# A trunk kernel: value products two pairs ahead of the scores, two pairs scored beside the output projection, another plan for the weight places

## The chip, the cores and the metric

One Trainium2 chip, 8 NeuronCores, each running the same program on its own data, with nothing sent between them. The metric is the device time in microseconds (us) of the slowest core. Engines: TensorE (PE), VectorE (DVE), ScalarE (ACT), GpSimd (POOL), and SyncE (SP), which here only issues DMAs.

## The reference

Two layers on 528 tokens (16 meta tokens and 512) of width 1024. Layer 0: half-step SwiGLU (width 2816), an attention mixer, half-step SwiGLU. Layer 1: the same with a pooling mixer. The attention mixer has eight stick-breaking heads and eight forgetting (FoX) heads of 64; below, a pair is one head of each kind.

```python
z = einsum(qa, ka) * scale
log_not = where(strict, log_sigmoid(-z), 0.0)
rest = cumsum(log_not, reverse=True) - log_not
a_w = where(strict, exp(log_sigmoid(z) + rest), 0.0)
p = softmax(where(causal, einsum(qb, kb) * scale + c_q - c_k, -inf))
y = concat([a_w @ va, p @ vb]) @ w_out
```

## The kernel before

Core c computes its own 64 tokens (and 16 before them for the pooling). The first SwiGLU, the keys and the values are made for all tokens of the prefix, the rest for 80 tokens. To keep float32 accuracy, each weight unit is split into a high part w_hi (ACT, L1014) and a low part w_lo (DVE, L1325), and a product takes three matmuls a tile. The split weights stand in a ring of RING = 4 units, so the split of a unit waits until PE has finished the unit four splits earlier.

The weights are a stream of 300 units of 512 KB (128 x 1024), used in order: keys 68 to 75 (from K_AT), queries 76 to 83 (Q_AT), values 84 to 91 (V_AT), output projection 92 to 99 (O_AT; 92, 93 and 94 are split, 95 to 99 used raw), the second and third SwiGLU from 100 and 166, the pool weights 232 and 233, the last SwiGLU from 234. A place (slot) holds one unit. There are 32: nine `raw` (0 to 8), six `freed_raw` (9 to 14), eight `more_raw` (15 to 22, free when the last value product is done, since its input stands there) and nine `kv_raw` (23 to 31, where keys and values stand; place 23 + j is free when pair KV_LAST[j] is weighed, which is pair 0, 1, 2, 3, 4, 5, 6, 7, 7). A table made ahead of time (L171 to L182) gives each unit the place with the earliest due time, the lower number first where they tie. SP runs through the units in order: `fetch(u)` (its DMA is L467) waits for the place's last user (its low split, or PE's use of it where it isn't split) or for the stage that frees it. It waits at one unit before it looks at the next.

In the attention the queues of PE, ACT and DVE are written out by hand. PE: `values(i)` (48 matmuls; L702 for the first two of eight tiles, L515 for the rest), `turn_values(i)` (5 transposes, L717), `pair_scores(m)` (8 matmuls L743 and 4 of L749), `turn_probs(m, h)` (5 transposes each, L759), `weigh_values(m)` (20 small matmuls, L773), `project(m)` (L797). ACT: abs, exp, ln of the stick scores (L1169, L1173, L1177), exponent of the FoX scores (L1185), stick weights (L1181), copies of turned probabilities (L1194, L1195), copy of a weighed output (L1200). DVE: scaling of a value product (L1543), masks (L1556), maximum (L1581), copies of turned values (L1561, L1562), sum (L1569), scan (L1571) and difference (L1573) of the stick scores, normalisation (L1586, L1588).

There is one PSUM place for stick scores and one for FoX scores: `pair_scores(m)` waits for the difference (stick_read) and the FoX exponent (fox_read) of the pair ahead. The weighed output stands in the rest of a bank of the FoX scores, so `weigh_values` waits for fox_read, and the next scores for o_ready, the copy of the output.

Before, step i on PE is values(i), with weigh_values(i - 2) in its middle, then pair_scores(i), turn_values(i), turn_probs(i - 1). `before_result_of(u)` stands in the queues of ACT and DVE for the splits whose ring place is free once the unit ahead of u is done.

Of the kernel before, what the change touches and what calls it, by code (L numbers as in the profile page):

```python
# [18 lines left out]
F32 = mybir.dt.float32  # L19
# [170 lines left out]
def trunk(nc, xT, weights, w_fg, b_fg, pad, gains_d, pool_scale, g_final, consts_d, out):  # L190
    ctx = ExitStack()
    with ctx:
# [27 lines left out]
        o_all = sb("o_all", [P, DK, Q], F32, outs)  # L220
        outs.close()
# [9 lines left out]
        e_buf = sb("e_buf", [Q, T], F32, mixing)  # L231
        cum = sb("cum", [Q, T], F32, mixing)
        probs = [sb(f"probs{i}", [Q, T], F32, mixing) for i in range(2)]
        o_hi = sb("o_hi", [P, O_SPLIT, Q], F32R, mixing)
        o_lo = sb("o_lo", [P, O_SPLIT, Q], F32R, mixing)
        sb("mixing_gap", [P, T - 2 * O_SPLIT * Q], F32, mixing)
# [173 lines left out]
        def value_pair(i):  # L410
            return psum[2 if i == 1 else 0][:, :, 0:HALF]
# [89 lines left out]
        def _(pe):  # L501
# [185 lines left out]
            def values(i):  # L687
# [3 lines left out]
                if i == 0:  # L691
                    pe.wait_ge(drained, drained_by(Q_AT - 1))
                elif i > 1:
                    pe.wait_ge(v_tail, i)
                whi, wlo = ring_of(step_of(u))
                for e in (1, 0):
                    if e == 0 and i > 1:
                        pe.wait_ge(v_ready, i)
                    for k in range(2):
                        blk = slice(k * P, (k + 1) * P)  # L700
                        for w, a in ((whi, x_hi), (whi, x_lo), (wlo, x_hi)):
                            nc.tensor.matmul(psum[2 if i == 1 else 0][:, e, 0:HALF], w[:, blk],  # L702
                                             a[:, k, e * HALF:(e + 1) * HALF],
                                             start=(k == 0 and w is whi and a is x_hi), stop=False)
                for k in range(2, DK):
                    if i == 0 and k == DK // 2:
                        turn_queries()
                    if i >= 2 and k == 5:
                        weigh_values(i - 2)
                    in_step(u, 2 if i == 1 else 0, k)  # L710

            def turn_values(i):
                pe.wait_ge(drained, drained_by(Q_AT - 1) + i + 1)
                if i == 1:
                    pe.wait_ge(v_ready, 1)
                for j, (k0, kn) in enumerate(KEYS):
                    mm = nc.tensor.transpose(psum[0][0:kn, j // 4, j % 4 * P:(j % 4 + 1) * P], v_t[:, k0:k0 + kn], ident)  # L717
                mm.then_inc(v_turned, 1)

            def turn_queries():  # L720
# [5 lines left out]
                mm.then_inc(q_turned, 1)  # L726

            def pair_scores(m):
# [8 lines left out]
                if m >= 2:  # L737
                    pe.wait_ge(o_ready, m - 1)
# [15 lines left out]
            def turn_probs(m, h):  # L754
                pe.wait_ge(probs_ready if h else weights_ready, m + 1)
                if m >= 1:
                    pe.wait_ge(pt_out[h], m)
                for j, (k0, kn) in enumerate(KEYS):
                    mm = nc.tensor.transpose(turned_probs(h)[0:kn, j, :], probs[h][:, k0:k0 + kn], ident[0:Q, 0:Q])  # L759
                mm.then_inc(p_turned[h], 1)  # L760

            def weigh_values(m):
# [234 lines left out]
        def _(act):  # L997
# [167 lines left out]
            def stick_abs(m):  # L1165
                act.wait_ge(stick_masked, m + 1)
                if m >= 1:
                    act.wait_ge(weights_ready, m)
                nc.scalar.activation(two(e_buf[:, :]), scores(0), ACT.Abs).then_inc(abs_done, 1)  # L1169

            def stick_exp(m):
                act.wait_ge(abs_done, m + 1)
                nc.scalar.activation(e_buf[:, :], e_buf[:, :], ACT.Exp, scale=-1.0).then_inc(exp_done, 1)  # L1173

            def stick_ln(m):
                act.wait_ge(exp_done, m + 1)
                nc.scalar.activation(e_buf[:, :], e_buf[:, :], ACT.Ln, bias=1.0).then_inc(ln_done, 1)  # L1177

            def stick_weights(m):
                act.wait_ge(stick_read, m + 1)  # L1180
                nc.scalar.activation(probs[0][:, :], e_buf[:, :], ACT.Exp).then_inc(weights_ready, 1)  # L1181

            def fox_exp(m):
                act.wait_ge(max_done, m + 1)
                nc.scalar.activation(two(probs[1][:, :]), scores(1), ACT.Exp, bias=stats[:, m % 2, 0:1],  # L1185
# [129 lines left out]
        def _(dve):  # L1315
# [242 lines left out]
            def values_out(i):  # L1558
                dve.wait_ge(v_turned, i + 1)
                kn = KEYS[-1][1]  # L1560
                nc.vector.tensor_copy(v_of(i)[0:kn, 4, :], psum[0][0:kn, 1, 0:P]).then_inc(v_tail, 1)  # L1561
                nc.vector.tensor_copy(v_of(i)[:, 0:4, :], psum[0][0:KTILE, 0, :].rearrange("p (j c) -> p j c", j=4))\  # L1562
                  .then_inc(v_ready, 1)

            def sticks(m):

                e = e_buf[:, :]
                dve.wait_ge(ln_done, m + 1)
                nc.vector.scalar_tensor_tensor(two(e), scores(0), 0.0, two(e), ALU.max, ALU.add).then_inc(sp_done, 1)  # L1569
                dve.wait_ge(sp_done, m + 1)  # L1570
                nc.vector.tensor_tensor_scan(cum[:, :], ones_tok, e, 0.0, ALU.mult, ALU.add).then_inc(cum_done, 1)  # L1571
                dve.wait_ge(cum_done, m + 1)
                nc.vector.tensor_tensor(two(e), scores(0), two(cum[:, :]), ALU.subtract).then_inc(stick_read, 1)  # L1573
# [10 lines left out]
            def fox_probs(m):  # L1584
# [3 lines left out]
                nc.vector.tensor_scalar(probs[1][:, :], probs[1][:, :], stats[:, m % 2, 2:3], None, ALU.mult)\  # L1588
# [268 lines left out]
```

## Time and profile before

| what | value |
|---|---|
| median of 3 runs | 844.24 us |
| time of the profiled execution | 842.27 us |
| its span, slowest core | 840.4 us (cores: 837.3 to 840.4) |
| mean granted TensorE clock of a core | 0.983 to 0.992 |
| busy PE, DVE, ACT | 801.4, 558.3, 434.0 us |
| HBM read | 159.4 MB, 190 GB/s over the span |

The span runs from the first to the last instruction of a core; the execution's time holds 1.9 us more. Busy time is a union of intervals, and its share of the span mixes stages with different limits.

### The profile page before, as it was taken

The numbers are of one execution on the slowest core, as the hardware profiler recorded it, in microseconds if no ns is written. First come the engines' busy times: TensorE is split into PE (matmuls) and PEld (weight loads), VectorE is DVE, ScalarE is ACT, GpSimd is POOL, SyncE is SP. The second block draws the span as 40 slices with busy tenths as digits, with TensorE's granted clock in tenths as the row PEclk, the third lists the DMA queues.
The fourth block names the chain that finished last, engine by engine and source line by source line (L and its number), as shares of the span: only waits on it lengthen the run. The fifth ranks groups of instructions, "written<-read, shape, count | busy, mean of one in ns | idle before, by whom it ended". The sixth has DMA issues, their size and how long they took to land.

```text
span 840.4 us, 13730 instructions; the slowest of 8 cores (837.3 to 840.4 us)
## 1 busy us (share of the span) xinstructions
PE 801.4 (95%) x5475; PEld 648.4 (77%) x5475; DVE 558.3 (66%) x789; ACT 434.0 (52%) x704; POOL 4.8 (1%) x14
## 2 busy tenths in 40 slices
PE   7889999999999999999999999999999999999765
PEld 4789999999999999999997888656665666642111
DVE  3989953598863589665536777679998999931001
ACT  4556641266651266554225555578888888820001
POOL 0000000000000000000000000000000000000000
PEclk8899999999999999999999999999999999999999
DMA  8513353133342132483227232699999999999995
GB/s 252 196 51 101 101 152 101 51 101 102 101 151 95 32 100 80 126 275 101 75 79 238 73 114 102 212 338 323 334 329 320 342 332 326 335 316 340 316 341 185
DMA packets 45054, 160.54 MB, mean 191 GB/s; under 512 B 5280, under 2 KB 5664, under 8 KB 44992
## 3 DMA queue, kind: packets, MB, share of 16 engines
q1 hardware_dynamic: 44512, 158.95, 58.1%
q8 instruction: 43, 0.70, 0.3%
q0 software_dynamic: 320, 0.60, 0.3%
q14 instruction: 19, 0.16, 0.1%
q10 hardware_dynamic: 160, 0.13, 0.0%
HBM read 159.40 MB, written 0.26 MB: 190 GB/s over the span
## 4 chain that ended last, share of the span: by engine, by line
PE 83%; DMA 8%; DVE 5%; ACT 2%; issue 1%; SPq 0%; DVEq 0%; ACTq 0%
PE pair L600 23%; PE pair L643 15%; PE pair L848 14%; PE pair L515 10%; DMA kv_raw<-weights 7%; PE pair L872 7%; PE pair L953 2%; PE pair L797 2%; PE pair L702 2%; DVE w_lo L1325 1%; PE pair L682 1%; DMA h<-xT 1%; PE pair L743 1%; PE pair L773 1%; PE pair L974 1%
## 5 line engine op out<-in xcount | busy, mean ns | idle before, releaser
L1014 ACT ACTIVATE w_hi<-raw 128x512 fp32r<-128x512 f32 (+2 forms) x222 | 169.5, 778 | 114.6 <-PE pair L643 69.5
L1325 DVE TENSOR_TENSOR w_lo<-raw,w_hi 128x512 fp32r<-128x512 f32 (+2 forms) x222 | 191.7, 875 | 34.9 <-ACT w_hi L1014 32.0
L600 PE MATMUL pair<-xs_hi,w_hi 128*128 128x264 f32 x560 | 158.8, 284 | 3.0 <-ACT pair L1070 2.0
L600 PE MATMUL pair<-xs_lo,w_hi 128*128 128x264 f32 x560 | 159.5, 285 | 0.0
L600 PE MATMUL pair<-xs_hi,w_lo 128*128 128x264 f32 x560 | 158.8, 284 | 0.0
L600 PEld LDWEIGHTS pair<-xs_hi,w_hi 128*128 128x128 f32 x560 | 105.5, 188 | 3.5 <-DVE w_lo L1325 2.6
L600 PEld LDWEIGHTS pair<-xs_hi,w_lo 128*128 128x128 f32 x560 | 105.4, 188 | 0.0
L600 PEld LDWEIGHTS pair<-xs_lo,w_hi 128*128 128x128 f32 x560 | 105.1, 188 | 0.0
L643 PE MATMUL pair<-hid_hi,w_hi 128*128 128x264 f32 x352 | 71.7, 285 | 0.0
L643 PE MATMUL pair<-hid_lo,w_hi 128*128 128x264 f32 x352 | 71.5, 285 | 0.0
L643 PE MATMUL pair<-hid_hi,w_lo 128*128 128x264 f32 x352 | 71.2, 283 | 0.0
L848 PE MATMUL pair<-w_hi,px_hi 128*80 128x512 f32 x176 | 55.6, 397 | 1.6 <-DVE w_lo L1325 0.6
L643 PEld LDWEIGHTS pair<-hid_hi,w_lo 128*128 128x128 f32 x352 | 54.7, 189 | 0.0
L643 PEld LDWEIGHTS pair<-hid_lo,w_hi 128*128 128x128 f32 x352 | 54.6, 188 | 0.0
L848 PE MATMUL pair<-w_lo,px_hi 128*80 128x512 f32 x176 | 54.6, 391 | 0.0
L848 PE MATMUL pair<-w_hi,px_lo 128*80 128x512 f32 x176 | 54.5, 391 | 0.0
L643 PEld LDWEIGHTS pair<-hid_hi,w_hi 128*128 128x128 f32 x352 | 54.4, 189 | 0.0
L1495 DVE SCALAR_TENSOR_TENSOR h<-pair,h 128x528 f32<-128x528 f32 x24 | 17.0, 708 | 53.1 <-PE pair L643 53.1
L1325 DVE TENSOR_TENSOR w_lo<-freed_raw,w_hi 128x1024 fp32r<-128x1024 f32 x37 | 44.9, 1218 | 10.5 <-ACT w_hi L1014 9.9
L515 PE MATMUL pair<-x_hi,w_hi 128*128 128x264 f32 x224 | 46.7, 289 | 0.8 <-issue 0.8
L1014 ACT ACTIVATE w_hi<-freed_raw 128x1024 fp32r<-128x1024 f32 x37 | 39.0, 1058 | 16.3 <-PE pair L515 14.7
L1325 DVE TENSOR_TENSOR w_lo<-kv_raw,w_hi 128x1024 fp32r<-128x1024 f32 x36 | 43.9, 1223 | 3.8 <-ACT w_hi L1014 2.4
(247 smaller groups left out, 1360.3 us busy)
## 6 DMA issues: line engine op xcount, KB each, us to landing
raw<-weights SPq DMA_DIRECT2D x137, 512.0 KB, 6.8
kv_raw<-weights SPq DMA_DIRECT2D x56, 512.0 KB, 18.8
freed_raw<-weights SPq DMA_DIRECT2D x51, 512.0 KB, 18.0
more_raw<-weights SPq DMA_DIRECT2D x48, 512.0 KB, 19.2
raw<-weights SPq DMA_DIRECT2D x8, 384.0 KB, 4.0
h<-xT SPq DMA_DIRECT2D x3, 528.0 KB, 7.3
h<-xT SPq DMA_DIRECT2D x2, 264.0 KB, 9.1
consts<-constants SPq DMA_DIRECT2D x1, 304.0 KB, 12.5
```

The source lines that it names most:

```text
L515: mm = nc.tensor.matmul(psum[at][:, e, 0:HALF], w[:, blk], a[:, k, e * HALF:(e + 1) * HALF], start=(k == 0 and w is whi and a is x_hi), st ...
L600: mm = nc.tensor.matmul(to, w[:, blk], a[:, j, k, :], start=j < 2 and k == i == 0, stop=k == DK // 2 - 1 and i == 2, skip_group_check=True)
L643: mm = nc.tensor.matmul(psum[m % 4][:, e, 0:HALF], w[:, blk], a[:, l, e * HALF:(e + 1) * HALF], start=(l == 0 and w is whi and a is hid_hi ...
L682: mm = nc.tensor.matmul(psum[2][0:Q, e, :], a[:, k, 0:Q], w[:, e * 512:(e + 1) * 512], start=(k == 0 and a is x_hi and w is whi), stop=(k ...
L702: nc.tensor.matmul(psum[2 if i == 1 else 0][:, e, 0:HALF], w[:, blk], a[:, k, e * HALF:(e + 1) * HALF], start=(k == 0 and w is whi and a i ...
L797: mm = nc.tensor.matmul(psum[0][0:Q, e, :], a, w[:, at], start=m == i == 0, stop=m == DK - 1)
L848: mm = nc.tensor.matmul(psum[1][0:n, c % 2, :], a[:, k, 0:n], w[:, at], start=(k == 0 and a is px_hi and w is whi), stop=(k == DK - 1 and ...
L872: mm = nc.tensor.matmul(psum[0][0:n, e, :], a[:, c % 2, t, 0:n], w[:, at], start=(begin and a is ph_hi and w is whi), stop=(end and w is wlo))
L953: mm = nc.tensor.matmul(psum[1][t * OWN:(t + 1) * OWN, c % 2, 0:wide], x_last[:, k % 4, k // 4 * OWN:(k // 4 + 1) * OWN], w[:, (2 * kk + t ...
L1014: nc.scalar.activation(ring_of(step)[0][:, 0:source.shape[-1]], source, ACT.Copy).then_inc(hi_ready, 1)
L1325: nc.vector.tensor_tensor(lo[:, 0:n_cols], source, hi[:, 0:n_cols], ALU.subtract).then_inc(lo_ready, 1)
L1495: nc.vector.scalar_tensor_tensor(two(h[:, m, :]), pair(m % 4), 0.5, two(h[:, m, :]), ALU.mult, ALU.add)\
```

## The change

Scores of pair m (0 to 5) come inside value product m + 2, turnings of values inside the next product (0 to 3) or behind their own (4 to 7), turnings of probabilities (1 to 4) behind product m + 3, weighing m (0 to 3) behind product m + 4. Pairs 6 and 7 are scored after the last value product, the latter between projections. e_buf, which now holds the stick weights too, and fox_buf are two deep. o_hi and o_lo move to another part of SBUF. The first four value products alternate between PSUM pairs 0 and 2. On DVE the stick sum of pair m comes behind the scaling of product m + 2, and the scan behind the copies of those values.

The plan of places takes other due times: by the ring where a unit is split (`let_go`), without RING for the six and the eight places, and by a table of when each pair is weighed for the kv places. With it unit 105, 106 and 107 take places 11, 12 and 13; units 108, 110 and 112 the kv places 23, 24 and 25; 109 and 111 places 14 and 6; unit 113 takes place 4 (last user: unit 100), units 114 to 121 places 15 to 22, unit 122 place 26, unit 123 place 5 (last user 101), unit 124 place 8 (last user 102). Before, units 105, 107, 109, 111 and 113 took places 23 to 27, units 106, 108, 110 and 112 places 11 to 14, unit 114 place 1 (last user 94), and units 115 to 122 places 15 to 22.

The core of the diff; left out are the accesses renamed to the two-deep buffers, and the values' waits, which go by the bank that each product writes (`probs(m, 0)` is e_buf[m % 2]).

```diff
-def split_when(pair):
-    return V_AT + pair + 2 + RING if pair < DK - 2 else O_AT + 3 * (pair - DK + 2) + 2 + RING
-
-
+def let_go(u):
+
+    if O_AT + O_SPLIT <= u < O_AT + DK or u >= POOL_AT:
+        return u + 1
+    before = FOLLOWS[low_count(u) - 1]
+    return STEPS[before][0] + 1 if before >= 0 else 0
+
+
+VALUE_IN = (0, 2, 0, 2, 0, 0, 0, 0)
+WEIGHED_AFTER = (V_AT + 4, V_AT + 5, V_AT + 6, V_AT + 7, O_AT + 1, O_AT + 3, O_AT + 5, O_AT + 6)
 SLOT, TAKEN, LAST = [], [], []
 _free = [(0, s) for s in range(RAW)]
-_free += [(K_AT - DK + RING, RAW + s) for s in range(FREED)]
-_free += [(V_AT + DK - 1 + RING, RAW + FREED + s) for s in range(MORE)]
-_free += [(split_when(KV_LAST[j]), RAW + FREED + MORE + j) for j in range(KV)]
+_free += [(K_AT - DK, RAW + s) for s in range(FREED)]
+_free += [(V_AT + DK, RAW + FREED + s) for s in range(MORE)]
+_free += [(WEIGHED_AFTER[KV_LAST[j]] + 1.5, RAW + FREED + MORE + j) for j in range(KV)]
 for _u in range(UNITS):
     _at, _s = min(_free)
     _free.remove((_at, _s))
-    _free.append((_u + 1, _s))
+    _free.append((let_go(_u), _s))
     TAKEN.append(SLOT.count(_s))
     LAST.append(max((i for i, x in enumerate(SLOT) if x == _s), default=None))
     SLOT.append(_s)
...
-                if m >= 2:
-                    pe.wait_ge(o_ready, m - 1)
+                if weighed[0]:
+                    pe.wait_ge(o_ready, weighed[0])
+                scored[0] = m + 1
...
+                else:
+                    pe.wait_ge(v_ready, 4)
...
-                pe.wait_ge(fox_read, min(m + 2, DK))
+                pe.wait_ge(fox_read, scored[0])
                 if m >= 1:
                     pe.wait_ge(o_ready, m)
+                weighed[0] = m + 1
...
-            for i in range(DK):
-                values(i)
-                pair_scores(i)
-                turn_values(i)
-                if i >= 1:
-                    turn_probs(i - 1, 1)
-                    turn_probs(i - 1, 0)
+            values(0, (4, turn_queries, 0))
+            values(1, (2, turn_values, 0))
+            values(2, (2, turn_values, 1), (5, pair_scores, 0))
+            values(3, (2, turn_values, 2), (5, pair_scores, 1))
+            values(4, (2, turn_values, 3), (5, turn_probs, 0), (6, pair_scores, 2))
+            turn_probs(1)
+            turn_values(4)
+            weigh_values(0)
+            values(5, (5, pair_scores, 3))
+            turn_probs(2)
+            turn_values(5)
+            weigh_values(1)
+            values(6, (5, pair_scores, 4))
+            turn_probs(3)
+            turn_values(6)
+            weigh_values(2)
+            values(7, (5, pair_scores, 5))
+            turn_probs(4)
+            turn_values(7)
+            weigh_values(3)
+            pair_scores(6)
             project(0)
+            turn_probs(5)
             project(1)
+            weigh_values(4)
             project(2)
-            weigh_values(DK - 2)
+            weigh_values(5)
+            pair_scores(7)
             project(3)
+            turn_probs(6)
             project(4)
-            turn_probs(DK - 1, 1)
-            turn_probs(DK - 1, 0)
             project(5)
-            weigh_values(DK - 1)
+            weigh_values(6)
+            turn_probs(7)
             project(6)
+            weigh_values(7)
             project(7)
...
-                if m >= 1:
-                    act.wait_ge(weights_ready, m)
-                nc.scalar.activation(two(e_buf[:, :]), scores(0), ACT.Abs).then_inc(abs_done, 1)
+                nc.scalar.activation(two(probs(m, 0)), scores(0), ACT.Abs).then_inc(abs_done, 1)
...
-            for m in range(DK):
-                before_result_of(V_AT + m)
+            def stick_and_fox(m):
                 stick_abs(m)
                 stick_exp(m)
+                stick_ln(m)
+                fox_exp(m)
+
+            for i in range(2):
+                before_result_of(V_AT + i)
+            for m in range(6):
+                before_result_of(V_AT + m + 2)
+                stick_and_fox(m)
                 if m >= 1:
                     probs_out(m - 1, 1)
-                stick_ln(m)
-                if m >= 1:
                     probs_out(m - 1, 0)
-                fox_exp(m)
-                before_result_of(V_AT + m + 1)
+                if m >= 2:
+                    output_high(m - 2)
                 stick_weights(m)
-                if 1 <= m < DK - 1:
-                    output_high(m - 1)
+            before_result_of(O_AT)
+            stick_and_fox(6)
+            probs_out(5, 1)
+            probs_out(5, 0)
+            output_high(4)
             before_result_of(O_AT + 1)
-            output_high(DK - 2)
+            output_high(5)
+            stick_weights(6)
+            stick_and_fox(7)
             before_result_of(O_AT + 2)
-            probs_out(DK - 1, 1)
-            probs_out(DK - 1, 0)
+            probs_out(6, 1)
+            probs_out(6, 0)
             before_result_of(O_AT + 3)
+            stick_weights(7)
+            output_high(6)
+            probs_out(7, 1)
+            probs_out(7, 0)
             nc.scalar.preload_act_table_set("sqrt_and_others")
-            output_high(DK - 1)
+            output_high(7)
...
-            for m in range(DK):
-                before_result_of(V_AT + m)
-                if m == 0:
-                    queries()
-                values(m)
+            def masks(m):
                 mask(m, 0)
                 mask(m, 1)
                 fox_max(m)
-                values_out(m)
-                sticks(m)
+
+            for i in range(2):
+                before_result_of(V_AT + i)
+                if i == 0:
+                    queries()
+                values(i)
+                before_result_of(V_AT + i + 1)
+                values_out(i)
+            for m in range(6):
+                masks(m)
+                values(m + 2)
+                stick_sum(m)
+                values_out(m + 2)
+                stick_scan(m)
                 fox_probs(m)
-                if 1 <= m < DK - 1:
-                    output_low(m - 1)
+                if m >= 2:
+                    output_low(m - 2)
+                before_result_of(V_AT + m + 3)
+            for m in range(6, DK):
+                masks(m)
+                stick_sum(m)
+                stick_scan(m)
+                fox_probs(m)
+                before_result_of(O_AT + 2 * m - 12)
+                before_result_of(O_AT + 2 * m - 11)
             before_result_of(O_AT + 3)
```

## Rows read from the trace of the kernel before

**Rows 1.** The page, part 2: 40 slices of 21.0 us, busy tenths and GB/s.
```profile
PE   7889999999999999999999999999999999999765
...
DMA  8513353133342132483227232699999999999995
GB/s 252 196 51 101 101 152 101 51 101 102 101 151 95 32 100 80 126 275 101 75 79 238 73 114 102 212 338 323 334 329 320 342 332 326 335 316 340 316 341 185
```
**Rows 2.** Chain that ended last, in order of time: start, us, what.
```profile
419.95 23.36 PE pair L515 x192
...
526.85 0.84 PE pair L773 x20
...
533.72 4.36 PE pair L797 x18
...
545.78 3.60 PE pair L797 x8
...
771.17 21.59 DMA kv_raw<-weights
...
833.00 1.10 PE pair L974 x4
```
**Rows 3.** Windows: PE, PEld, DVE, ACT, POOL busy, PEclk, DMA share, GB/s.
```profile
530.00:540.00 10.00, 9.42 (x69) 6.10 (x69) 8.20 (x13) 7.03 (x14) 0.00 (x0) 1.00 0.80 251
540.00:550.00 10.00, 9.79 (x52) 4.08 (x50) 3.73 (x4) 3.63 (x8) 0.00 (x0) 1.00 1.01 317
580.00:620.00 40.00, 40.00 (x182) 25.94 (x181) 37.40 (x40) 32.86 (x38) 0.00 (x0) 1.00 1.01 329
...
760.00:800.00 40.00, 32.61 (x132) 7.98 (x128) 2.30 (x5) 1.42 (x3) 0.00 (x0) 0.96 0.99 326
800.00:840.00 40.00, 25.57 (x121) 6.38 (x117) 3.78 (x10) 3.29 (x8) 0.00 (x0) 0.97 0.77 263
```
**Rows 4.** Timeline of the SyncE queue: start, us, what it asks for.
```profile
518.09 0.33 SPq L467 DMA_DIRECT2D freed_raw<-weights  x1
518.47 0.43 SPq L467 DMA_DIRECT2D kv_raw<-weights  x1
...
528.28 0.33 SPq L467 DMA_DIRECT2D raw<-weights  x1
530.11 5.37 SPq L467 DMA_DIRECT2D more_raw<-weights  x8
```
**Rows 5.** Timeline of PE, last value product and what follows.
```profile
522.97 0.36 PE L702 MATMUL pair<-x_hi,w_hi 128*128 128x264 f32 x1
...
530.01 1.12 PE L743 MATMUL pair<-kv,q_t 64*80 64x264 f32 x8
...
531.69 0.76 PE L717 MATMUL pair<-consts,v_t 128*112 128x128 f32 x5
532.29 0.86 PE L759 MATMUL pair<-consts,probs 80*112 80x80 f32 x10
```
**Rows 6.** Timeline of DVE, the last pair's chain.
```profile
530.12 0.71 DVE L1543 TENSOR_TENSOR v_t<-pair,rinv 128x528 f32<-128x528 f32 x1 [1.86 <-PE pair L515]
...
532.90 0.68 DVE L1562 COPY kv<-pair 112x512 f32<-112x512 f32 x1
533.96 0.70 DVE L1569 SCALAR_TENSOR_TENSOR e_buf<-pair,e_buf 80x528 f32<-80x528 f32 x1 [0.38 <-ACT e_buf L1177]
534.69 1.25 DVE L1571 TENSOR_TENSOR_SCAN cum<-ones,e_buf 80x528 f32<-80x528 f32 x1
535.98 0.70 DVE L1573 TENSOR_TENSOR e_buf<-pair,cum 80x528 f32<-80x528 f32 x1
...
540.19 1.22 DVE L1325 TENSOR_TENSOR w_lo<-raw,w_hi 128x1024 fp32r<-128x1024 f32 x1 [0.62 <-ACT w_hi L1014]
```
**Rows 7.** Timeline of ACT, the last pair's weights and a high split.
```profile
536.72 0.65 ACT L1181 ACTIVATE probs<-e_buf 80x528 f32<-80x528 f32 x1 [0.72 <-DVE e_buf L1573]
...
539.11 1.05 ACT L1014 ACTIVATE w_hi<-raw 128x1024 fp32r<-128x1024 f32 x1
```

More of the change, by code:

```diff
@@ L230, in trunk @@
         mixing = ExitStack()
-        e_buf = sb("e_buf", [Q, T], F32, mixing)
+        e_buf = [sb(f"e_buf{i}", [Q, T], F32, mixing) for i in range(2)]
+        fox_buf = [sb(f"fox_buf{i}", [Q, T], F32, mixing) for i in range(2)]
         cum = sb("cum", [Q, T], F32, mixing)
[L233 to L236, printed above, removed]
         turned = sb("turned", [KTILE, 2 * NKT * 2 * Q], F32, mixing)
@@ L410, in value_pair, with turned_value, probs @@
         def value_pair(i):
-            return psum[2 if i == 1 else 0][:, :, 0:HALF]
+            return psum[VALUE_IN[i]][:, :, 0:HALF]
+        def turned_value(i):
+            return psum[VALUE_IN[i]]
+        def probs(m, h):
+            return (fox_buf if h else e_buf)[m % 2][:, :]
         def mask_of(h):
@@ L684, in _, with values @@
                 mm.then_inc(unit_done, 1)
-            def values(i):
+            def values(i, *within):
                 u = V_AT + i
@@ L692, in values @@
                     pe.wait_ge(drained, drained_by(Q_AT - 1))
-                elif i > 1:
+                elif i == 1:
+                    pe.wait_ge(q_out, 2)
+                elif i <= 4:
+                    pe.wait_ge(v_ready, i - 1)
+                else:
                     pe.wait_ge(v_tail, i)
@@ L696, in values @@
                 for e in (1, 0):
-                    if e == 0 and i > 1:
+                    if e == 0 and i > 4:
                         pe.wait_ge(v_ready, i)
@@ L701, in values @@
                         for w, a in ((whi, x_hi), (whi, x_lo), (wlo, x_hi)):
-                            nc.tensor.matmul(psum[2 if i == 1 else 0][:, e, 0:HALF], w[:, blk],
+                            nc.tensor.matmul(psum[VALUE_IN[i]][:, e, 0:HALF], w[:, blk],
                                              a[:, k, e * HALF:(e + 1) * HALF],
@@ L705, in values, with turn_queries @@
                 for k in range(2, DK):
[L706 to L710, printed above, removed]
+                    for at, what, n in within:
+                        if at == k:
+                            what(n)
+                    in_step(u, VALUE_IN[i], k)
             def turn_values(i):
                 pe.wait_ge(drained, drained_by(Q_AT - 1) + i + 1)
-                if i == 1:
-                    pe.wait_ge(v_ready, 1)
                 for j, (k0, kn) in enumerate(KEYS):
-                    mm = nc.tensor.transpose(psum[0][0:kn, j // 4, j % 4 * P:(j % 4 + 1) * P], v_t[:, k0:k0 + kn], ident)
+                    mm = nc.tensor.transpose(turned_value(i)[0:kn, j // 4, j % 4 * P:(j % 4 + 1) * P], v_t[:, k0:k0 + kn],
+                                             ident)
                 mm.then_inc(v_turned, 1)
-            def turn_queries():
+            def turn_queries(_):
                 pe.wait_ge(q_out, 2)
@@ L1166, in stick_abs @@
                 act.wait_ge(stick_masked, m + 1)
-                if m >= 1:
-                    act.wait_ge(weights_ready, m)
-                nc.scalar.activation(two(e_buf[:, :]), scores(0), ACT.Abs).then_inc(abs_done, 1)
+                nc.scalar.activation(two(probs(m, 0)), scores(0), ACT.Abs).then_inc(abs_done, 1)
             def stick_exp(m):
                 act.wait_ge(abs_done, m + 1)
-                nc.scalar.activation(e_buf[:, :], e_buf[:, :], ACT.Exp, scale=-1.0).then_inc(exp_done, 1)
+                nc.scalar.activation(probs(m, 0), probs(m, 0), ACT.Exp, scale=-1.0).then_inc(exp_done, 1)
             def stick_ln(m):
                 act.wait_ge(exp_done, m + 1)
-                nc.scalar.activation(e_buf[:, :], e_buf[:, :], ACT.Ln, bias=1.0).then_inc(ln_done, 1)
+                nc.scalar.activation(probs(m, 0), probs(m, 0), ACT.Ln, bias=1.0).then_inc(ln_done, 1)
             def stick_weights(m):
                 act.wait_ge(stick_read, m + 1)
-                nc.scalar.activation(probs[0][:, :], e_buf[:, :], ACT.Exp).then_inc(weights_ready, 1)
+                nc.scalar.activation(probs(m, 0), probs(m, 0), ACT.Exp).then_inc(weights_ready, 1)
             def fox_exp(m):
                 act.wait_ge(max_done, m + 1)
-                nc.scalar.activation(two(probs[1][:, :]), scores(1), ACT.Exp, bias=stats[:, m % 2, 0:1],
+                nc.scalar.activation(two(probs(m, 1)), scores(1), ACT.Exp, bias=stats[:, m % 2, 0:1],
                                      accum_out=stats[:, m % 2, 1:2]).then_inc(fox_read, 1)
@@ L1560, in values_out, with stick_sum, stick_scan @@
                 kn = KEYS[-1][1]
[L1561 to L1562 removed]
+                nc.vector.tensor_copy(v_of(i)[0:kn, 4, :], turned_value(i)[0:kn, 1, 0:P]).then_inc(v_tail, 1)
+                nc.vector.tensor_copy(v_of(i)[:, 0:4, :], turned_value(i)[0:KTILE, 0, :].rearrange("p (j c) -> p j c", j=4))\
                   .then_inc(v_ready, 1)
[L1565 to L1567 removed]
+            def stick_sum(m):
                 dve.wait_ge(ln_done, m + 1)
[L1569 removed]
+                nc.vector.scalar_tensor_tensor(two(probs(m, 0)), scores(0), 0.0, two(probs(m, 0)), ALU.max, ALU.add)\
+                  .then_inc(sp_done, 1)
+            def stick_scan(m):
                 dve.wait_ge(sp_done, m + 1)
[L1571 removed]
+                nc.vector.tensor_tensor_scan(cum[:, :], ones_tok, probs(m, 0), 0.0, ALU.mult, ALU.add).then_inc(cum_done, 1)
                 dve.wait_ge(cum_done, m + 1)
[L1573 removed]
+                nc.vector.tensor_tensor(two(probs(m, 0)), scores(0), two(cum[:, :]), ALU.subtract).then_inc(stick_read, 1)
             ones_tok = ones[0:Q, 0:1].to_broadcast([Q, T])
```

13 lines of the change are left out of this document (10 added, 3 removed).

## The prediction

> **What bounds the kernel now.** I read the slices of the page first, because they show stages with different limits. TensorE (PE) is busy at nine tenths in nearly every slice, but the line DMA has 9s from slice 26 on (counted from 0; it begins at 546 us) to the last but one, at 316 to 342 GB/s, while in slices 22 to 24 (462 to 525 us), in the attention, it is at 2 or 3 tenths [rows 1]. The chain that ended last then tells which of the two carries the end: from 771 us its long steps are weights that a DMA brings, and the last four matmuls follow such a landing at 833.0 [rows 2]. The windows agree: from 530 on the DMA share is 0.80 and then 0.99 to 1.01, while PE stands idle for 7.4 us of 760 to 800 and 14.4 us of 800 to 840 [rows 3]. So behind the attention the end of the kernel is the end of a stream: it began at some moment with so many units left, and each costs 512 KB / 328 GB/s = 1.60 us (329 in 580 to 620, 326 in 760 to 800) [rows 3].
>
> The SyncE queue (SP) shows when that stream begins. It asks for the units in their order, and waits at each until its place is free. In each period of 10.2 us of the attention two places come free: 112 and 113 are asked for at 518.1 and 518.5, 114 at 528.3; at 530.1, with the end of the last value product, eight places come free together and units 115 to 122 are asked for [rows 4]. DMA is full from there on: 185 units from 530.1, 185 x 1.60 = 296, gives 826.1; the last landing is at 833.0, so 6.9 us go to filling the queue (0.80 in 530 to 540 is 2 us of them) and to its end. I carry these 6.9 us over unchanged.
>
> Within the attention PE is the bound: tenths of 9 in all its slices [rows 1], idle for only 0.58 us in 530 to 540 and 0.21 in 540 to 550 [rows 3]. Reordering can't shorten it by more than about 1 us. So two questions decide: when does the stream become full, and with how many units left?
>
> **The end of the last value product (T).** Before, T = 530.0, where the last score follows it [rows 5]; the rows show the last period, and the seven ahead of it repeat the pattern. All matmuls stay; what counts is what stands ahead of T.
> - Moved behind T: one score step (1.68: 530.01 to 531.69), two turnings of probabilities (0.86 less overlap, 0.84 each), three weighings (0.84) [rows 2, 5]: -1.7 - 1.7 - 2.5 = -5.9.
> - Steps put inside a value product cost a break. A product alone is 5.84 us (a quarter of the 23.36 in [rows 2]); the one from 522.97 to 530.01 holds one weighing: 7.04 - 0.84 - 5.84 = 0.36 for the break and the product's slow first tiles; I take 0.25 a break. There are 7 such breaks before (query turning, six weighings) and 12 after (query turning, four value turnings, six scores, one probability turning): +1.3.
> - New PE waits ahead of T, about +1.8. Score 1 needs the difference (L1573) of pair 0, which on VectorE (DVE) now stands behind the copies of values 2, and these behind a turning inside product 3: the scan starts 3.1 us into product 3 and the difference ends at 3.1 + 1.25 + 0.70 = 5.1 [rows 6]; PE gets there after 1.5 + 0.9 + 2.2 = 4.6: 0.6 with the hand-over. Behind product 4, ScalarE (ACT) reaches pair 2 only after the split of unit 91, which stands behind pair 0's probabilities: 0.3 at the turning, 0.6 at weighing 0, whose bank needs the exponent of pair 2 (L1185). Turnings 5 and 6 wait 0.13 each for a DVE copy of 0.71 that starts when the product ends.
> So T = 530.0 - 5.9 + 1.3 + 1.8 = 527.2, 2.8 us earlier.
>
> **From T to the full stream.** This is the step the forecast rests on. The new plan gives unit 113 place 4, whose last user is unit 100, and only behind it places 15 to 22 for units 114 to 121 (I ran through the plan: unit 100's split and the eight places have the same due time, and the lower place goes first). SP waits in order, so the eight places, free at T, stand behind the low split of unit 100. That split follows T itself (the ring is four deep: 91, 92, 93, 94, 100), and both engines do it late. DVE after T: values copy 0.71 from T + 0.1, sum of pair 5 0.70, two value copies till T + 2.3 (they wait for turning 7), scan 1.25, difference 0.70 -> T + 4.3. ACT: weights of pair 5 0.65, then the high split 1.06 -> T + 6.0; DVE: low split 1.22 -> T + 7.2 [rows 6, 7]. So unit 113 is asked for at 527.2 + 7.2 = 534.4. Units up to 112 were asked for at the low split of 94 (estimated 524, some 7 us behind the end of product 6, in the same order as above) and are in by then: SP has issued two units fewer than before. One cause is that the kv places need weighings, which come two pairs later.
>
> Shift of the stream: (534.4 - 530.1) + 2 x 1.60 = **+7.5 us**. The 2.8 us that T is early are more than given back to the 7.2.
>
> Is the queue fed afterwards? 113 to 122 follow at once (weighing 3 is at T + 2.3), 123 at the low split of 101 (T + 14), 124 at that of 102, which on DVE stands behind the whole of pair 7: T + 21.9 = 549. The eleven units from 534.4 + 2 last till 554, so there are 5 us in hand.
>
> **The end of the attention on PE.** Behind T stand four probability turnings, one value turning, five weighings, two scores, three projections in three products (18 matmuls 4.36) and five in one (two take 3.60): 4 x 0.84 + 0.6 + 5 x 0.84 + 2 x 1.68 + 4.36 + 5 x 1.8 = 24.9 us of work [rows 2, 5]. Waits: score 6 needs the difference of pair 5 at T + 4.3, and PE is there at T + 2.4: 2.2 with the hand-over (before, a score began 8.5 us after the end of the one ahead, now it would after 4.8). Weighing 4 needs the exponent of pair 6, behind the split of unit 100: 0.5. Score 7 directly follows weighing 5 and needs its copy (L1200): 0.5; projection 7 likewise follows weighing 7: 0.5. Turnings 4 to 7: 0.1. Sum of the waits 3.8, together 28.7: 555.9 against 549.4 [rows 2], +6.5 us. PE has some 15 us in hand in the tail (7.4 and 14.4 idle from 760 [rows 3], some 6 of them behind the last matmul), so these 6.5 us lie beside the stream and cost nothing; if that cover were gone, they'd be the whole bill, less than 7.5. The two-deep buffers e_buf and fox_buf only allow the overlap and cost nothing; ACT's operations keep their number and their one table. The new order of places in the first 73 units moves asks there by one unit, where DMA is at 0.3 to 0.5: nothing.
>
> **Clock.** In 530 to 540 PE waits 0.58 us and its granted clock stays at 1.00, the higher level; in 760 to 800, with 7.4 us idle in many pieces, it is 0.96 [rows 3]. By the first row the new waits, 2.2 at most, cost nothing beyond themselves; the second leaves room for a fall of the clock at the longest of them, which is the last rival. The Trainium skill (TensorE: Matmul & The Clock Gate, Part 1) says that an array left idle is put to half clock until it has been busy again; by that rule the wait at score 6 could bring that rival about.
>
> **Sum.** The profiled execution is 842.3 (span 840.4): 842.3 + 7.5 = 849.8. The median of the runs is 844.2, so I say 844.2 + 7.5 = 851.7, 0.9% slower. That is within the 2% (16.9 us) that a measurement of this kernel can tell from no change.
>
> **Rivals.**
> 1. Not slower. The eight places are asked for at T, ahead of unit 100's: 187 units from 527.2 is -2.9 + 3.2 = +0.3, 844.5; if breaks and waits ahead of T cost nothing either, T is 524.1: -2.8, 841.4. For: T itself comes early, and my T + 7.2 is a sum of six steps on two engines, each of which could be shorter. Against: fetch waits for one unit after the other, and in the plan unit 113 is ahead of the eight; in [rows 4] too nothing is asked for between 518.5 and the split at 528.3 though the queue is empty. 0.15.
> 2. The end is PE's, not the stream's: +6.5, 850.7. Against: [rows 2]. 0.1.
> 3. Slower by over 2%: SP stands dry a second time, at unit 124. Place: the low split of 102 behind both last pairs' chains. Price: 1 us for each us that it comes after about 552. A pair's chain from score to weights is 6.3 us alone (from the end of L743's eight at 531.1 to 536.72 + 0.65 = 537.4 [rows 5, 7]); if both are wholly exposed, which is 12.6 of wait in place of 2.7, the ask is at 559 and the price 7; with waits ahead of T that are longer by 2.5 as well, 844.2 + 7.5 + 9.5 = 861.2. For: DVE is at 0.82 in 530 to 540. Against: the chains have 5 to 8 us of PE work beside them. 0.05.
> 4. The clock falls at score 6. Ten us of PE work at half clock take 20, unit 124 is asked for at about 557 instead of 549, 5 us past the point: 844.2 + 12.5 = 856.7. For: the clock of 0.96 where PE waits often. Against: 1.00 beside the wait of 0.58 [rows 3]. 0.05.
> The forecast itself has 0.65, with a range of its own of 848 to 855 (each us on T and on the split is one).
>
> **Range and chances.** The forecast's range, the not-slower rival down to 843 and the clock rival: 843 to 857 leaves out about 1 in 10 to 2 in 10. Only rival 3 and a share of scatter are over 2% slower, 0.05; over 2% faster nothing in the profile gives: 0.02; within: 0.93.
>
> **What would show it.** Right: SP's ask for unit 113 stands alone, some 7 us after the last value product, with nine or ten asks right behind it; DMA share near zero in the 5 us ahead; PE waits at score 6 for e_buf's difference for about 2 us; the end stays on DMA landings with PE idle between. Wrong: eight asks at T, or a PE chain without landings at the end, or a second gap in SP's queue at 545 to 555 with a DMA share under 0.9.

## The result, and the profile after

The changed kernel takes 857.2 us in the median of 4 runs, the kernel before 844.5 us (4 runs): ratio 1.0134, 95% interval 1.0119 to 1.0149. One run of each (918.4 and 915.7) shows one die at a lower clock and is left out of the ratio. It is within 2%, but a clear loss, of 12.8 us by the medians and 10 to 12.6 us by the ratio, where 7.5 were forecast. The profiled execution is 857.5 (span 855.7, core 2) against 842.3 (span 840.4): +15.2.

The SyncE queue around the last value product, which has to be laid beside [rows 4] (start, us, what it asks for):

```profile
528.65 0.33 SPq L478 DMA_DIRECT2D raw<-weights  x1
529.02 0.43 SPq L478 DMA_DIRECT2D kv_raw<-weights  x1
538.98 0.33 SPq L478 DMA_DIRECT2D raw<-weights  x1
539.36 4.62 SPq L478 DMA_DIRECT2D more_raw<-weights  x8
544.02 0.71 SPq L478 DMA_DIRECT2D kv_raw<-weights  x1
545.63 8.34 SPq L478 DMA_DIRECT2D raw<-weights  x2
```

The ask at 538.98 is unit 113, alone, the eight places come right behind it. It waits for the low split of unit 100, which DVE does behind the high split of ACT. PE of after (start, us, operation; in brackets the idle time ahead and what ended it), which answers to [rows 5]; L777 turns probabilities, L759 is a score, L796 a weighing, L820 a projection:

```profile
531.53 0.51 PE L777 MATMUL pair<-consts,fox_buf 80*112 80x80 f32 x5
...
536.13 1.12 PE L759 MATMUL pair<-kv,q_t 64*80 64x264 f32 x8 [2.03 <-DVE e_buf L1627]
...
542.04 0.92 PE L796 MATMUL pair<-turned,kv 112*64 112x80 f32 x20 [0.50 <-ACT fox_buf L1224]
...
545.76 1.12 PE L759 MATMUL pair<-kv,q_t 64*80 64x264 f32 x8 [0.43 <-ACT o_all L1239]
...
558.19 1.92 PE L820 MATMUL pair<-raw,o_all 128*80 128x512 f32 x4 [0.43 <-ACT o_all L1239]
```

and DVE of after, with the difference and the low split (for [rows 6]):

```profile
535.37 0.70 DVE L1627 TENSOR_TENSOR e_buf<-pair,cum 80x528 f32<-80x528 f32 x1
...
537.73 1.23 DVE L1378 TENSOR_TENSOR w_lo<-raw,w_hi 128x1024 fp32r<-128x1024 f32 x1 [1.06 <-ACT w_hi L1055]
```

T, the end of the last value product, is 531.53, where the first turning follows it. The difference ends at T + 4.5, the low split of unit 100 at T + 7.4, and the ask follows at T + 7.45. So this part looks as the prediction drew it. What does not fit it is T itself, which was to come at 527.2. The windows of after (columns as in [rows 3]) say where to look:

```profile
10.00:20.00 10.00, 7.29 (x32) 4.72 (x31) 5.60 (x9) 5.91 (x10) 0.00 (x0) 0.81 0.45 146
20.00:30.00 10.00, 8.43 (x30) 5.85 (x30) 6.84 (x12) 3.43 (x8) 0.00 (x0) 0.67 0.22 72
30.00:40.00 10.00, 5.41 (x29) 4.88 (x30) 5.31 (x8) 3.89 (x7) 0.00 (x0) 0.83 0.16 54
...
535.00:540.00 5.00, 3.87 (x29) 2.65 (x30) 3.83 (x8) 2.42 (x4) 0.00 (x0) 1.00 0.01 3
540.00:545.00 5.00, 4.50 (x50) 2.89 (x50) 3.76 (x6) 3.83 (x10) 0.00 (x0) 1.00 0.87 224
...
760.00:800.00 40.00, 34.41 (x160) 10.86 (x158) 4.50 (x11) 3.48 (x7) 0.00 (x0) 1.00 1.00 330
```

The same three windows of the kernel before:

```profile
10.00:20.00 10.00, 6.61 (x27) 4.66 (x25) 5.42 (x9) 5.50 (x9) 0.00 (x0) 0.75 1.00 320
20.00:30.00 10.00, 8.77 (x40) 6.25 (x40) 8.40 (x15) 6.20 (x12) 1.17 (x2) 0.74 0.98 332
30.00:40.00 10.00, 8.86 (x71) 8.44 (x70) 9.80 (x13) 3.11 (x6) 0.00 (x0) 1.00 0.35 112
```

The first 40 us are different. DMA is full there before (320 and 332 GB/s) and at 0.45, 0.22 and 0.16 after; PE does 5.41 us of work in 30 to 40 in place of 8.86. The chain of after, which ends as before on landings with four matmuls behind the last, has new links at its beginning, too:

```profile
5.63 9.09 DMA raw<-weights
17.39 3.01 PE pair L629 x12
25.57 3.96 DMA raw<-weights
33.21 3.71 DMA raw<-weights
...
829.98 18.31 DMA freed_raw<-weights
```

And SyncE's queue in this stretch, first of after, then of before:

```profile
5.63 35.14 SPq L478 DMA_DIRECT2D raw<-weights  x5
```
```profile
5.73 3.57 SPq L467 DMA_DIRECT2D raw<-weights  x5
```

The first five weight units take 35.14 us to ask for, not 3.57. The cause can be read in the diff. `let_go(u)` returns 0 for a unit whose low split has no split four ahead of it (`FOLLOWS` is -1), which is so for units 0 to 3. So place 0, given to unit 0, goes back into the list with due time 0 and is the lowest of those due at 0: units 0 to 4 all get place 0, while places 1 to 8 stand empty. SyncE waits for the low split of each before it asks for the next, and DVE and ACT then wait for a lone transfer (ahead of the high split of the fourth unit, at 36.95, ACT stands idle for 5.18 us). The first value product of the two kernels, before and then after:

```profile
454.23 0.29 PE L702 MATMUL pair<-x_hi,w_hi 128*128 128x264 f32 x1
```
```profile
460.65 0.29 PE L717 MATMUL pair<-x_hi,w_hi 128*128 128x264 f32 x1
```

6.4 us late; over all cores the medians of the first scaled values on DVE are 7.0 apart (460.3 and 467.3).

So there were two terms to be told apart: a start that seems to cost 6 to 7, and an attention whose value products take 531.53 - 460.65 = 70.9 us where they took 530.01 - 454.23 = 75.8. T is 4.9 us early, not 2.8. By the prediction's formula the stream is late by (538.98 - 530.11) + 3.2 = 12.1 us. The 3 us more that the two profiled executions are apart (187 units x 1.60 from 538.98 end at 838.2, the last landing is at 848.3: 10.1 for the filling and the end, not 6.9) are in none of its terms, and their cause is open. In the medians they are not there: with the median of the eight cores for the ask of unit 113, 538.96, and for the ask of the eight places before, 529.61, the formula gives 12.5, and the median times are 12.8 apart.

### The profile page after: what moved, and what is told of

Read it like the earlier page. It is cut to its first block, busy times and chain, and to the rows that moved or that the text cites. A ratio compares the mean times of both kernels' runs of the same rounds, so it can differ in the third digit from the quotient of the medians.

```text
span 855.7 us, 13725 instructions; the slowest of 8 cores (850.9 to 855.7 us)
## 1 busy us (share of the span) xinstructions
PE 808.6 (94%) x5475; PEld 653.1 (76%) x5475; DVE 557.9 (65%) x789; ACT 433.7 (51%) x704; POOL 4.8 (1%) x14
## 4 chain that ended last, share of the span: by engine, by line
PE 76%; DMA 11%; DVE 5%; SPq 3%; ACT 3%; issue 1%; DVEq 0%; ACTq 0%
PE pair L611 23%; PE pair L654 15%; PE pair L889 14%; PE pair L526 9%; DMA raw<-weights 7%; PE pair L913 6%; SPq L478 3%; DMA more_raw<-weights 2%; DMA freed_raw<-weights 2%; DVE w_lo L1378 2%; PE pair L717 1%; PE pair L693 1%; ACT w_hi L1055 1%; PE pair L820 1%; PE pair L759 1%
```

## The experiments

These runs came in two sets, each with the kernel before beside it: 841.4 us with E1, E2, E3 and E5, 840.9 with E4, E6, E7 and E8. Only ratios and differences to that kernel are compared.

**E1: the start alone mended**, all else as in the change.

```diff
-    return STEPS[before][0] + 1 if before >= 0 else 0
+    return STEPS[before][0] + 1 if before >= 0 else u + 1
```

> The changed kernel with one edit in the plan of places: the first four units are due when they are used, not at 0, so units 0 to 8 get nine different places. Theory (two costs, one at each end of the plan): in the changed kernel units 1 to 4 are each asked for only after the low split of the one before, and everything behind them is 7.0 us late (first value matmul at 460.7 on the median core, 453.7 before); the rest of the loss is unit 113's ask behind unit 100's split. So the first value matmul goes back to about 454, unit 113 is asked for at about 532, and the time is 857.2 - 7.0 = 850.2 us. Rival (the late start is given back, because the stream of weights ends the kernel and is full only from 539 on; the excess over the forecast comes from a slower tail): 855 or more.

Measured: 846.5 against 841.4, ratio 1.0058 (1.0038 to 1.0078): +5.0. Of the 12.8 us 7.8 are gone by the medians (6.4 by the two ratios). The DMA share in 10 to 20 and 20 to 30 is 0.99 and 0.94 again, the first value product starts at 453.30:

```profile
10.00:20.00 10.00, 7.37 (x33) 4.79 (x31) 5.32 (x9) 5.49 (x9) 0.00 (x0) 0.82 0.99 331
```

Unit 113 is asked for at 531.2 to 532.4 on the eight cores, so the stream is late by about 2 + 3.2. What is left is the loss that the prediction was about, and it is smaller than 7.5. The 850.2 expected were +5.7 over the 844.5 of the kernel before in its first runs, so this came out as worked out.

**E5: the same defect put into the kernel before**, nothing else.

```diff
-    _free.append((_u + 1, _s))
+    _free.append((_u + 1 if _u >= RING else 0, _s))
```

> The kernel before with only the start's defect put in: the first four units leave their place at due time 0, so units 0 to 4 share place 0. Theory: +7.0 us, 851.5 us, and the first value matmul at about 460.7. Rival (a late start is given back before the stream is full): 844.5 to 846.

Measured: 847.4, ratio 1.0068 (1.0048 to 1.0087): +5.9 by the medians, 4.0 to 7.3 by the ratio, for the 7.0 expected. Its first five asks take 34.78 us, and the first scaled values are 4 to 7 us late. So the start costs about 6 us with the old attention and 6.4 to 7.8 with the new one, shown by taking it out of one kernel and putting it into the other.

**E3: the new order of work with the plan of places of before.** In it unit 113 has a kv place, whose pair the new order weighs two products later.

```diff
+def split_when(pair):
+    return V_AT + pair + 2 + RING if pair < DK - 2 else O_AT + 3 * (pair - DK + 2) + 2 + RING
...
-_free += [(K_AT - DK, RAW + s) for s in range(FREED)]
-_free += [(V_AT + DK, RAW + FREED + s) for s in range(MORE)]
-_free += [(WEIGHED_AFTER[KV_LAST[j]] + 1.5, RAW + FREED + MORE + j) for j in range(KV)]
+_free += [(K_AT - DK + RING, RAW + s) for s in range(FREED)]
+_free += [(V_AT + DK - 1 + RING, RAW + FREED + s) for s in range(MORE)]
+_free += [(split_when(KV_LAST[j]), RAW + FREED + MORE + j) for j in range(KV)]
...
-    _free.append((let_go(_u), _s))
+    _free.append((_u + 1, _s))
```

> The changed order on PE, ACT and DVE with the plan of places of the kernel before. Theory of the stream: the start is as before; unit 111 waits for weighing 3 and unit 113 for weighing 4, at about 536, and the eight places stand behind it: 536 with 187 left against 530.1 with 185 is +5.9 + 3.2 = +9.1, 853.5 us. Rival (the order alone is what helps or harms, the plan nothing): the same time as with the changed plan and a mended start.

Measured: 852.2, ratio 1.0126 (1.0106 to 1.0146): +10.8 for the 9.1 expected. Unit 113 is asked for at 536.1 to 539.2, at 537.2 in the median of the cores where 536 was expected; with that the formula gives 10.8 too. The rival is out: with the changed plan and a mended start (E1) it was +5.0.

**E4: the old order of work with the new plan**, its start mended.

> The order of the kernel before on PE, ACT and DVE with the changed plan of places, its start mended. Theory: in this order too unit 113 waits for the low split of unit 100, at about 537.6 here, and the eight places stand behind it: 537.6 with 187 units left against 530.1 with 185: +7.5 + 3.2 = +10.7 us over the kernel before. Rival (the plan is neutral and the loss is the order's): within 1 us of the kernel before.

Measured: 851.8 against 840.9, ratio 1.0129 (1.0114 to 1.0144): +10.9, where 10.7 were worked out and the rival had no loss. Its queue (columns as above):

```profile
527.10 0.33 SPq L473 DMA_DIRECT2D raw<-weights  x1
...
537.27 0.33 SPq L473 DMA_DIRECT2D raw<-weights  x1
537.64 7.13 SPq L473 DMA_DIRECT2D more_raw<-weights  x8
```

T is where it was before (528.8 on this core, and the last values are scaled at 528.7 to 529.8 on the eight), the eight places come free there, and yet they are asked for 8.8 us later, behind one unit whose place needs a split. No PE work was moved: the plan alone does it. That is the prediction's central step, seen by itself. The queue is two units behind here as well (187 are left), so the later weighings, which the prediction names as one cause of that, are not needed for it.

**E2: E1, and the eight places due before unit 100's**, so that SyncE asks for them at T.

```diff
-_free += [(V_AT + DK, RAW + FREED + s) for s in range(MORE)]
+_free += [(V_AT + DK - 0.4, RAW + FREED + s) for s in range(MORE)]
```

> The edit of the start, and the eight places of the last value product's input are due a little earlier, so they go to units 113 to 120 and unit 121 gets the place of unit 100. Theory of the stream (its end is the ask that makes it full, plus 1.60 us for each unit left): product 7 ends at about 524.5, eight asks follow at once with 187 units left, against 530.1 with 185 before: -5.6 + 3.2 = -2.4, so 842.1 us, 8 us under the kernel with only the start mended. Rival (PE's attention, which ends some 5 us later than before, sets the end): 850 us, the same as with only the start mended.

Measured: 844.6 against 841.4, ratio 1.0040 (1.0026 to 1.0055): +3.2, where a gain of 2.4 was expected: a miss. The eight are asked for at T:

```profile
524.82 4.63 SPq L478 DMA_DIRECT2D more_raw<-weights  x8
532.08 0.33 SPq L478 DMA_DIRECT2D raw<-weights  x1
532.45 0.50 SPq L478 DMA_DIRECT2D kv_raw<-weights  x1
541.05 8.49 SPq L478 DMA_DIRECT2D raw<-weights  x2
```

but then comes the place of the prediction's third rival: unit 124, in the group at 541.05, is asked for at 549.2. The eleven units ahead of it last till about 524.8 + 11 x 1.60 = 542.4, plus what was still under way. Two windows of this core (core 2):

```profile
530.00:535.00 5.00, 5.00 (x22) 3.25 (x19) 2.97 (x6) 3.39 (x7) 0.00 (x0) 0.52 0.97 324
...
545.00:550.00 5.00, 5.00 (x40) 2.43 (x39) 4.90 (x7) 3.69 (x10) 0.00 (x0) 1.00 0.08 34
```

and the same of core 0:

```profile
530.00:535.00 5.00, 4.48 (x33) 3.01 (x33) 3.28 (x6) 3.49 (x9) 0.00 (x0) 1.00 1.03 309
545.00:550.00 5.00, 5.00 (x48) 2.47 (x47) 2.53 (x3) 3.42 (x8) 0.00 (x0) 1.00 0.52 182
```

A share of 0.08 in 5 us is a dry queue. I had counted with 5 us in hand at unit 124, but that was for a stream that began 7 us later; a stream that begins at T eats them and 2 more. The clock adds to it: on core 2 it is 0.52 behind the wait at score 6, on core 0 it is 1.00; unit 124 follows at 549.2 or 546.4, and the spans are 842.5 or 836.7 (841.5 to 842.5 on five such cores, 838.2 on a sixth where the clock came back sooner, 836.7 and 837.1 on the two others).

**E6: a plan by the moments at which places really come free**: E2, and due times for the places of units 100 to 103 and of pairs 4 and 5 that put the kv places ahead of splits that come late.

```diff
+LATER = {100: 92.6, 101: 94.5, 102: 97.2, 103: 98.6}
...
+    if u in LATER:
+        return LATER[u]
...
-WEIGHED_AFTER = (V_AT + 4, V_AT + 5, V_AT + 6, V_AT + 7, O_AT + 1, O_AT + 3, O_AT + 5, O_AT + 6)
+WEIGHED_AFTER = (V_AT + 4, V_AT + 5, V_AT + 6, V_AT + 7, O_AT - 0.4, O_AT + 0.6, O_AT + 5, O_AT + 6)
```

> As the kernel with the eight places first, and behind them the places in the order in which they really come free: unit 121 takes the place of weighing 3, 123 and 124 those of weighings 4 and 5, and only then the places of the splits of units 101, 102 and 103. In the kernel with the eight places first SP's queue ran dry a second time: unit 124 was asked for at 549, DMA share 0.08 in 545 to 550 on core 2. Theory (that second gap took back what the early ask gave): no gap now, the stream is full from 524.6 with 187 units left, so 5.6 - 3.2 = 2.4 us under the kernel before, about 839 if that one is at 841.4. Rival (the place order behind the eight doesn't matter, the rest of the difference is PE's): about 3 us over the kernel before, as measured for the eight places first.

Measured: 839.2 against 840.9, ratio 0.9984 (0.9975 to 0.9993): a gain of 1.3 to 1.7 us. It is the first version with the new order that beats both kernels. How much of it is the order's is not shown: this plan was not run with the old order. The queue and the windows of its slowest core:

```profile
525.11 4.50 SPq L483 DMA_DIRECT2D more_raw<-weights  x8
529.65 0.64 SPq L483 DMA_DIRECT2D kv_raw<-weights  x1
...
538.89 2.72 SPq L483 DMA_DIRECT2D kv_raw<-weights  x2
541.65 8.70 SPq L483 DMA_DIRECT2D raw<-weights  x5
```
```profile
530.00:535.00 5.00, 5.00 (x19) 2.81 (x16) 2.77 (x6) 3.49 (x7) 0.00 (x0) 0.52 0.95 314
...
545.00:550.00 5.00, 5.00 (x37) 2.38 (x37) 4.84 (x7) 4.02 (x10) 0.00 (x0) 1.00 1.00 344
```

The share in 545 to 550 is 1.00 where E2 had 0.08, with the clock as low as there. The order of work, the waits and the clock of E6 are those of E2; only who gets which place is different, and that is worth 0.56%, 4.7 us (by the ratios, each against the kernel before in its own set).

**E8: E6 with the first projection ahead of score 6**, to fill the 2.03 us wait.

```diff
-            pair_scores(6)
             project(0)
+            pair_scores(6)
```

> The same with project(0) ahead of pair_scores(6) on PE, so that the wait of 2.03 us at the scores shrinks to some 0.7 us and no matmul is left out. Theory of the clock: the granted clock stays at 1.00 behind it on all cores (it fell to 0.50 on five or six of eight behind the wait of 2.03), and the projections come 2.5 us earlier on those cores. If the stream is full and never dry, this is beside it: the time is within 1 us of the kernel without the swap. If the asks behind the eight still hang on PE, it gains 2 us or more.

Measured: 839.7, ratio 0.9984 (0.9975 to 0.9993), the same as E6. The time came out as expected, the means did not: the clock, expected at 1.00 on all cores, fell on five. The wait was not filled but moved: 0.22 is left at score 6, and weighing 4, which needs the exponent that follows this score, waits 1.93. PE of core 1 of E8:

```profile
534.38 1.37 PE L801 MATMUL pair<-turned,kv 112*64 112x80 f32 x20 [1.92 <-ACT fox_buf L1229]
...
536.19 0.63 PE L825 MATMUL pair<-w_hi,o_lo 128*80 128x512 f32 x1
```

and of core 2:

```profile
534.75 0.91 PE L801 MATMUL pair<-turned,kv 112*64 112x80 f32 x20 [1.93 <-ACT fox_buf L1229]
...
535.89 0.39 PE L825 MATMUL pair<-w_hi,o_lo 128*80 128x512 f32 x1
```

One chain (sum, scan, difference, weights, score, exponent) has to be waited for, at whichever step PE asks for its result.

**E7: E8 with five float32 matmuls of 128x512 behind the last projection**, into a bank that nobody reads: 4.5 us more of PE work with no transfer of its own.

```diff
+            for _ in range(5):
+                nc.tensor.matmul(psum[1][:, 0, :], ones[:, :], consts[:, 0:512], start=True, stop=True)
```

> The kernel without the long wait, and five more float32 matmuls of 128x512 behind project(7), some 4.5 us of PE work whose result nobody reads (the output is the reference's). Theory of the stream: the end hangs on the DMA, PE has 15 us in hand: 0 to 0.5 us. Rival (PE sets the end): +4.5 us.

Measured: 841.7, ratio 1.0010 (1.0002 to 1.0019); E8 is 0.9984, so they cost 2.0 to 2.2 us. Neither 0 to 0.5 (hidden by the stream) nor 4.5 (PE is the bound): both expectations missed. The window of the slowest core in which they show is 560 to 570, first of E7, then of E8:

```profile
560.00:570.00 10.00, 10.00 (x46) 6.49 (x45) 6.75 (x9) 9.59 (x16) 0.00 (x0) 1.00 0.70 240
```
```profile
560.00:570.00 10.00, 10.00 (x45) 6.51 (x46) 6.81 (x10) 9.75 (x16) 0.00 (x0) 1.00 0.97 315
```

In E7 SyncE asks for nothing between the ask at 553.6 and the one at 563.65, in E8 (whose slowest core is the one with the longest low clock, see the last section) between 558.2 and 564.6. From one ask to the next these pauses are 10.1 and 6.4 us, on each of the eight cores. In 560 to 565 the DMA share is 0.57 to 0.92 on the eight cores of E7 and 0.97 to 1.01 on those of E8. A delay of PE so far ahead of the tail is thus not simply taken out of PE's idle time at the end: it also holds back places. That the 2 us come whole from this pause is read from these rows, not tested by itself.

## Why the prediction was right or wrong

- **The bound.** It held. The end is a landing (829.98 + 18.31) with four matmuls behind it, the stream runs at 330 GB/s in 760 to 800 (326 before), and PE idles in the tail. Most of what the runs differ by is a later start of the full stream: with the median ask of the eight cores less 529.6, and 3.2 more where 187 units are left, it is +5.4 for E1, +10.8 for E3, +11.5 for E4, +6.2 for E5 (185 left) and -1.9 for E6; measured were +5.0, +10.8, +10.9, +5.9 and -1.7. E2 and E7 have a second gap in it.
- **T.** Forecast 2.8 us earlier, measured 4.9 in relation to the first value product. The direction was right and the term of the sum that was mis-sized is the breaks. The waits ahead of T are where I put them, 1.54 together for 1.8:

```profile
486.74 1.12 PE L759 MATMUL pair<-kv,q_t 64*80 64x264 f32 x8 [0.70 <-DVE e_buf L1627]
...
500.92 0.76 PE L729 MATMUL pair<-consts,v_t 128*112 128x128 f32 x5 [0.34 <-DVE v_t L1596]
...
502.18 0.91 PE L796 MATMUL pair<-turned,kv 112*64 112x80 f32 x20 [0.50 <-ACT fox_buf L1224]
```

  With -5.9 for the moved steps and +1.5 for the waits, -0.5 is left where I had +1.3 for the breaks: PE's own work ahead of T became 6.4 us shorter, not 4.6. So the twelve breaks cost no more than the seven before.
- **From T to unit 113.** T + 7.45 for T + 7.2, by the same six steps in the same order (difference T + 4.5 for 4.3, low split T + 7.4 for 7.2). Unit 123 at T + 14.1 for 14, unit 124 at T + 22.1 for 21.9. Two units fewer, as said, though not for the cause named beside it (E4). E4 shows the step without the change around it.
- **The plan in the first 73 units: nothing.** This is the step that failed. I ran through the plan near unit 113 and took the rest of it for a shift by one unit, where "DMA is at 0.3 to 0.5". At the start of the kernel DMA is full, there is no queue that could cover anything, and the shift is not by one unit: five units on one place. It cost 6.4 us by the ratios (7.8 by the medians, 5.9 in the kernel before), and the first scaled values are 7.0 us later. The slices of [rows 1] had it: the first digit of DMA is 8, at 252 GB/s. Without this step the forecast would have been 2.5 too high (+5.0 in E1), since T is earlier.
- **The end of the attention on PE.** Waits of 2.03, 0.50, 0.43 and 0.43 for 2.2, 0.5, 0.5 and 0.5; from T to the end of the last projection 28.6 for 28.7. That it costs next to nothing held: E6, with these waits and a stream full from T on, is within 1.1 us of the -2.4 worked out for it. "15 us in hand" was too simple a bill all the same: E7 pays 2 of 4.5 us.
- **The clock.** On cores 0, 1 and 6 of the changed kernel it fell behind the wait at score 6, on the others it stayed at 1.00; between the last scaled value and score 7 the first take 15.0, 16.6 and 16.5 us, the others 14.0 to 14.1. So what I had as rival 4 happened in part, at 1.0 to 2.6 us of PE and not at ten, and beside the stream: with clocks fallen the spans are 855.4, 851.6 and 850.9, without 851.2 to 855.7. That the new waits "cost nothing beyond themselves" missed on these three cores. In E2 the fall reached the end, and in E8 the core that stayed low longest is the slowest.
- **The rivals.** Rival 1 (the eight at T) isn't what the plan did; E2 made it so and found rival 3 behind it, the dry queue at unit 124, that I had put 5 us away. Rival 2 (PE's end): no, the end is landings.
- **Range and time.** 857.2 is at the very edge of 843 to 857, 0.2 above it, and out of the forecast's own 848 to 855. It was inside "within 2%". The main mechanism was right and the second, at the start, was not seen. That the range was hardly passed is partly luck: the start put 6 to 8 us on top, and the earlier T took 2.5 back.

## What to carry to other kernels

When a table decides which buffer each load gets, run it from its first entry, and compare what it gives out with the table before, line by line; an edit meant for one stage had its greatest price at the other end of the kernel, where nothing was queued. An order of work and a plan of buffers belong together: either alone costs 10.8 or 10.9 us here, both as changed with a mended start 5.0 (E1), and both fitted win 1.3 to 1.7 (E6). A queue that waits in order is worth as much as its latest place, so give places out by when they come free, and after each mend look for the next place that is late.

## What the runs showed of the hardware

The same PE wait did different things to TensorE's clock on different cores. In the changed kernel all eight cores wait 2.03 or 2.04 us at score 6. Core 1 and core 2 behind it, 536 to 542:

```profile
536.00:542.00 6.00, 6.00 (x24) 3.62 (x21) 3.83 (x7) 3.76 (x7) 0.00 (x0) 0.50 0.43 147
```
```profile
536.00:542.00 6.00, 5.41 (x34) 3.37 (x34) 3.69 (x9) 4.38 (x8) 0.00 (x0) 1.00 0.24 72
```

0.50 is the lower level (1.2 GHz), 1.00 the higher (2.4 GHz). With the same wait it fell on 3 of 8 cores in the changed kernel, on 5 in E1, on 6 in E2 and in E6. In E8 the clock was 1.00 on every core from 530 to 534, behind the 0.22 us that were left at score 6, and fell behind the 1.93 us at weighing 4 on 5 cores; there a matmul of 128x512 takes 0.63 us beside 0.39. On four of them it was back at 1.00 by 541, while core 3 kept 1.00 until 537.2, 0.7 us after this weighing, and then 0.50 until about 547.5. It is the slowest core of that run, 839.3 us, with 835.2 to 837.1 on the others. The Trainium skill (TensorE: Matmul & The Clock Gate, Part 1) says that an idle array goes to half clock and comes back when it has been busy. The cores that fell agree with it, with 0.50 behind the wait and 1.00 again some us later; on the others 1.00 held behind the same wait of 2.03 us. What decides between the two is not shown here.
